# Third set first: the input projection's B columns move ahead of C and h, and VectorE sums their two sample rows

## The chip, the cores and the metric

The kernel runs on the 8 cores of one Trainium2 chip. Four of them (the odd ones) do the work, each for a quarter of the prompt's 256 tokens and two of the eight samples; the others only hold VectorE busy with a loop of memsets. Everything is float32. The metric is the device time of the slowest core in microseconds.

## What is computed

One step of a hybrid decoder layer for a prompt and for eight samples:

```python
xn = rms_norm(hp, norm_pre_mix)
q, k, v, gb, gc, hc = split_proj(xn @ w_in)        # 1024, 256, 256, 1024, 1024, 1024 columns
a = swa_prompt(q, k, v, sink, bias, mask)          # window 128; samples: swa_sample with the caches
u = gc * hc
c = gb * causal_conv(u_ext, conv_w, L)             # depthwise, width 3
mix = concatenate([a, c]) @ w_out
hp = hp + rms_norm(mix, norm_post_mix)
hp = hp + rms_norm(swiglu(rms_norm(hp, norm_pre_ffn), w_gate, w_up, w_down), norm_post_ffn)
```

## The kernel before, in words

**Rows and groups.** A core has 64 prompt tokens, two samples (NS = 2), two halo tokens, and 128 previous tokens for keys and values. They are cut into groups of 32: A and B hold the 64 own tokens, C the two samples and the halo (then padding), and four PREV groups the window ahead. A matmul takes 32 rows of one group as its stationary side, and 128 x n weights as the moving side; the four column quarters ("quads") of a set go to the four 32-row quarters of one PSUM bank.

**Sets and chunks.** The weights are a list of sets in a fixed order (line 61): S_Q, S_KV, S_C, S_H, S_B, S_OUT, then three pairs of gate and up (S_FF ...), then S_DOWN. Each set is a row of chunks of up to 1 MB, one or more slices of the 2048-long contraction: S_Q has chunks 0 to 7, S_KV 8 to 11, the next three sets 12 to 19, 20 to 27 and 28 to 35 (two slices of 256 columns a quad in each chunk), S_OUT 36 to 51, S_FF from 52. The SP queue streams them through a ring of 14 slots (line 351), in pairs of 2 MB; before it issues a pair it waits until TensorE has used the chunks that lie in those slots (`chunk_used`) and until VectorE has summed them, where it sums any (`summed`, line 346).

**TensorE** goes through the chunks in order (`products`, L633; L628 for keys and values). Behind fixed chunks, the constants E_..., it does a piece of the attention or the conv: E_KVT = 13 turns keys and values (L547), E_S = 15 makes the scores (L747), E_SD = 18 those of the samples (L759; waits for `s_out`, as it writes the scores' banks), E_P = 21 turns the probabilities (L768, L773; waits for `probs_ready`), E_PV = 25 (L784), E_PD = 27 and E_PVD = 29 (L808) the products with the values, E_UT = 31 turns u, E_BT = 37 turns B. `region_free` has the waits at the first slice of a set, for the banks that it takes over.

**VectorE** runs its own list in order: the scaled and turned x, a copy of the turned key cache (L921), a copy of the new key (L925), the scores plus bias (L930), their maximum and minimum (`minus_max`, L852 to L854), the same for the samples (L939), the normalising (`normalise`, L858 to L860), the copies of the attention (L951, L955), the product of C and h (`zu`, L960), the conv (L976 to L979), its product with B (L984), and the norms. GpSimd fills the bias in the meantime: it asks for the transfers, copies the conv state (L392), adds the mask to the bias (L396) and copies u's last columns out (L407).

**Summed chunks.** In S_OUT and later sets group C, of which only the two samples matter, isn't given to TensorE on every other chunk. VectorE multiplies such a chunk's weights (128 x 2048) by each sample's x, one value for each partition, and adds them up in two tiles `part` (L887 for the first, L890 for the rest, in `sums`). At the end of the set TensorE adds both tiles to the bank of C with a matmul against `fold` (`folded_in`, L593), which sums over the partitions. `SUMMED_K` lists the slices.

## Time and profile before

| | us |
|---|---|
| median of 3 runs | 510.93 (510.76 to 510.96) |
| the profiled execution, its own time | 510.84 |
| span of its slowest core (core 3) | 509.1 |
| spans of the other working cores (1, 5, 7) | 507.0, 508.8, 507.5 |
| TensorE matmul busy | 487.4 (96%) |
| VectorE busy | 323.4 (64%) |
| ScalarE, GpSimd busy | 49.7, 15.2 |

The times of all rows count from the first instruction of core 3. "Busy" of TensorE is pipelined matmuls laid over one another. A matmul in float32 appears as two instructions. A set of 256 columns takes 24 matmuls (48 instructions) for each chunk.

### The profile page before, as it was taken

How to read it: one execution, taken by the hardware profiler on the slowest of the kernel's cores; microseconds unless marked ns; L12 is line 12 of the kernel's file. 1: busy time of each engine (PE TensorE's matmuls, PEld its weight loads, DVE VectorE, ACT ScalarE, POOL GpSimd, SP SyncE). 2: the span in 40 equal slices, each digit the busy share in tenths (PEclk: the TensorE clock that was granted, in tenths of full speed). 3: DMA queues.
4: the chain of work that ended last, by engine and by line, in shares of the span. 5: the costliest groups of instructions: out<-in, count | busy, mean ns of one | idle time of the engine just before them, and what ended most of it. 6: DMA issues, size and time to landing. Idle time of an engine off the chain costs nothing.

```text
span 509.1 us, 11493 instructions; the slowest of 8 cores (446.8 to 509.1 us)
## 1 busy us (share of the span) xinstructions
PE 487.4 (96%) x5351; PEld 187.3 (37%) x5351; DVE 323.4 (64%) x234; ACT 49.7 (10%) x129; POOL 15.2 (3%) x29
## 2 busy tenths in 40 slices
PE   3969999999999999999999999999999999999995
PEld 3534346575643233233233332334343333322222
DVE  1003003411389147948969948969879799999943
ACT  3012000500020023010001010001000010000002
POOL 3000122000100000000000000000000000000000
PEclk9989999999999999999999999999999999999998
DMA  7999999989999997999999999999999999999951
GB/s 276 424 426 425 333 337 426 428 351 339 337 366 413 430 395 279 427 431 426 426 427 429 425 429 423 426 425 423 421 426 429 427 426 426 427 426 429 426 245 62
DMA packets 16367, 199.48 MB, mean 392 GB/s; under 512 B 2043, under 2 KB 2253, under 8 KB 3392
## 3 DMA queue, kind: packets, MB, share of 16 engines
q1 hardware_dynamic: 15120, 195.57, 93.2%
q0 software_dynamic: 1056, 2.96, 1.6%
q8 instruction: 42, 0.69, 0.5%
q10 hardware_dynamic: 144, 0.22, 0.1%
q14 instruction: 5, 0.04, 0.0%
HBM read 197.24 MB, written 1.50 MB: 390 GB/s over the span
## 4 chain that ended last, share of the span: by engine, by line
PE 75%; DMA 10%; DVE 7%; issue 6%; SPq 1%; ACT 0%
PE ps L633 62%; DMA ring<-in_weights 10%; DVE part_b L890 7%; PE ps L628 5%; PE ps L593 3%; PE ps L547 2%; SPq L351 1%; PE ps L784 0%; PE ps L768 0%; PE ps L773 0%; PE ps L604 0%; PE ps L747 0%; DVE y_sb L1029 0%; SPq L305 0%; DVE zg L875 0%
## 5 line engine op out<-in xcount | busy, mean ns | idle before, releaser
L633 PE MATMUL ps<-ring,xf 128*32 128x512 f32 (+1 forms) x1976 | 197.3, 557 | 0.0
L633 PEld LDWEIGHTS ps<-ring,xf 128*32 128x32 f32 x1976 | 63.4, 110 | 127.4 <-issue 127.4
L633 PE MATMUL ps<-ring,h_op 128*32 128x512 f32 x896 | 98.9, 593 | 3.2 <-DMA ring<-in_weights 3.2
L633 PE MATMUL ps<-ring,xt 128*32 128x256 f32 x1536 | 88.7, 388 | 5.0 <-DMA ring<-in_weights 5.0
L890 DVE SCALAR_TENSOR_TENSOR part_b<-ring,h_op,part_b 128x2048 f32<-128x2048 f32 x38 | 86.2, 2347 | 0.1
L890 DVE SCALAR_TENSOR_TENSOR part_a<-ring,xf,part_a 128x2048 f32<-128x2048 f32 (+1 forms) x36 | 75.3, 2167 | 0.0
L890 DVE SCALAR_TENSOR_TENSOR part_b<-ring,xf,part_b 128x2048 f32<-128x2048 f32 (+1 forms) x34 | 70.9, 2156 | 0.0
L633 PEld LDWEIGHTS ps<-ring,xt 128*32 128x32 f32 x1536 | 49.5, 112 | 40.6 <-DMA ring<-in_weights 6.0
L633 PEld LDWEIGHTS ps<-ring,h_op 128*32 128x32 f32 x896 | 27.9, 110 | 71.7 <-issue 60.1
L633 PE MATMUL ps<-ring,mix 128*32 128x512 f32 x336 | 37.0, 593 | 0.0
L628 PE MATMUL ps<-ring,xt 128*32 128x512 f32 x224 | 28.1, 595 | 0.0
L896 DVE TENSOR_TENSOR xt<-ps,const 128x512 f32<-128x512 f32 x7 | 4.6, 686 | 34.3 <-PE ps L547 34.2
L890 DVE SCALAR_TENSOR_TENSOR part_a<-ring,mix,part_a 128x2048 f32<-128x2048 f32 x10 | 22.8, 2348 | 0.1
L1012 DVE SCALAR_TENSOR_TENSOR gated<-ps,rstd,gated 128x512 f32<-128x512 f32 (+1 forms) x9 | 6.4, 706 | 22.4 <-ACT gated L533 22.2
L875 DVE TENSOR_TENSOR zg<-ps,gain 128x512 f32<-128x512 f32 x6 | 4.1, 689 | 25.2 <-ACT junk L421 25.2
L633 PEld LDWEIGHTS ps<-ring,mix 128*32 128x32 f32 x336 | 10.6, 110 | 23.3 <-issue 23.1
L925 DVE COPY kd<-kv_sb 128x4 f32<-128x4 f32 x1 | 0.2, 171 | 26.8 <-ACT kv_sb L475 26.8
L536 ACT ACTIVATE h_op<-ps 128x512 f32<-128x512 f32 (+1 forms) x9 | 4.7, 560 | 117.9 <-PE ps L547 117.9
L421 ACT ACTIVATE junk<-ps 128x512 f32<-128x512 f32 x6 | 3.6, 594 | 121.4 <-PE ps L633 121.4
L628 PEld LDWEIGHTS ps<-ring,xt 128*32 128x32 f32 x224 | 8.1, 109 | 17.8 <-issue 17.8
L1019 DVE SCALAR_TENSOR_TENSOR gated<-ps,rstd,gated 128x512 f32<-128x512 f32 (+1 forms) x9 | 6.2, 703 | 11.8 <-PE ps L593 11.6
L533 ACT ACTIVATE gated<-ps,rstd 128x512 f32<-128x512 f32 (+1 forms) x9 | 5.9, 652 | 76.1 <-PE ps L633 63.7
(141 smaller groups left out, 180.0 us busy)
## 6 DMA issues: line engine op xcount, KB each, us to landing
ring<-in_weights SPq DMA_DIRECT2D x76, 2048.0 KB, 15.2
ring<-in_narrow SPq DMA_DIRECT2D x16, 1536.0 KB, 12.2
ring<-in_weights SPq DMA_DIRECT2D x8, 1024.0 KB, 15.1
x_q<-in_x_in SPq DMA_DIRECT2D x1, 1024.0 KB, 19.1
x_q<-in_x_in SPq DMA_DIRECT2D x1, 768.0 KB, 5.2
bias<-bias_rows POOLq DMA_DIRECT2D x2, 384.0 KB, 12.1
gain<-in_gains POOLq DMA_DIRECT2D x1, 768.0 KB, 22.0
out_y_q<-y_sb SPq DMA_DIRECT2D x3, 256.0 KB, 2.0
```

The lines of the kernel that those rows point to most:

```text
L351: sp.dma_start(ring[:, at:at + size], rows[i // 2, :, from_:from_ + size]).then_inc(landed[c % RING], 16)
L533: nc.scalar.activation(gated[:, g, 0:n], acc(S_FF + 2 * i, g), ACT.Sigmoid, scale=scale_of(N_HP, g)).then_inc(sig_ready, 1)
L536: nc.scalar.activation(by_tile(h_op[:, H_TILE[i]:H_TILE[i + 1], GN * g:GN * g + GN], n // P), by_quad(ps[:, H_BANK[g], 0:n], n // P), ACT. ...
L547: return nc.tensor.transpose(out, in_, ident[0:n, 0:n])
L593: mm = nc.tensor.matmul(acc(s, C)[GN * j:GN * j + GN], fold[:, GN * t:GN * t + GN], part[(s - S_OUT) % 2][t][:, j * n:j * n + n], start=Fa ...
L628: mm = nc.tensor.matmul(acc(s_, g), operand(s_, g, k), slot_of(c)[:, at:at + 2 * KV], start=k == 0, stop=k == last)
L633: mm = nc.tensor.matmul(acc(s_, g)[GN * j:GN * j + GN], operand(s_, g, k), slot_of(c)[:, at:at + n], start=opens, stop=k == last and not ( ...
L875: nc.vector.tensor_tensor(zg[:, g], acc(s_, g), gain[:, which], ALU.mult).then_inc(zg_ready, 1)
L890: nc.vector.scalar_tensor_tensor(out=into, in0=slot_of(c), scalar=x, in1=into, op0=ALU.mult, op1=ALU.add).then_inc(summed, 1)
L896: return nc.vector.tensor_tensor(by_tile(xt[:, :, GN * g_at:GN * g_at + GN], SUBS), by_quad(ps[:, bank], SUBS), gains_.unsqueeze(3).broadc ...
L1012: nc.vector.scalar_tensor_tensor(out=gated[:, g, 0:n], in0=acc(S_FF + 2 * i, g), scalar=scale_of(N_HP, g), in1=gated[:, g, 0:n], op0=ALU.m ...
L1019: nc.vector.scalar_tensor_tensor(out=gated[:, g, 0:n], in0=acc(S_FF + 2 * i + 1, g), scalar=scale_of(N_HP, g), in1=gated[:, g, 0:n], op0=A ...
```

## The change

B's set goes from the fifth to the third place, C and h go one back. On all eight chunks of B's set, VectorE sums the samples' products; TensorE does groups A and B only, and folds the sums into C's bank (which this opens) behind chunk 23. VectorE does chunks 12 to 17 behind the copy of the key cache, chunk 18 behind the copy of the new key, chunk 19 behind the scores' minus-max. ScalarE's copies of the set's result change places accordingly. The conv's steps come later: VectorE's product of C and h stands behind its sums of S_OUT's chunks 37, 39 and 41, u is turned behind chunk 37 instead of 31, and B behind 31 instead of 37. The halo rows of B, which group C also held, aren't summed, as nothing uses them.

```diff
@@ -58,7 +58,7 @@
 ROW = D // QUADS
 SUBS = ROW // P
-S_Q, S_KV, S_C, S_H, S_B, S_OUT, S_FF = range(7)
+S_Q, S_KV, S_B, S_C, S_H, S_OUT, S_FF = range(7)
 FF_WIDTHS = [512, 512, 384]
 S_DOWN = S_FF + 2 * len(FF_WIDTHS)
 SETS = S_DOWN + 1
@@ -76,11 +76,11 @@
 NARROW = [c for c in range(CHUNKS) if WIDTH[SET_OF[c]] * QUADS * PER[SET_OF[c]] < SLOT]
 WIDE = [c for c in range(CHUNKS) if c not in NARROW]
 LEADS = [c for c in range(CHUNKS) if c % 2 == 0 or c < SINGLE_FIRST or c >= CHUNKS - SINGLE_LAST]
-SUMMED_K = {S_OUT: range(1, 12, 2), S_DOWN: range(1, 40, 2)}
+SUMMED_K = {S_B: range(DEPTH[S_B] // PER[S_B]), S_OUT: range(1, 12, 2), S_DOWN: range(1, 40, 2)}
 for s in range(S_FF, S_DOWN):
     SUMMED_K[s] = range(1, 14, 2)
 SUMMED_K[S_FF] = range(SKEW, 15, 2)
-SUMMED = [FIRST[s] + k for s in range(S_OUT, SETS) for k in SUMMED_K[s]]
+SUMMED = [FIRST[s] + k for s in sorted(SUMMED_K) for k in SUMMED_K[s]]
 H_TILE = [sum(FF_WIDTHS[:i]) * QUADS // P for i in range(len(FF_WIDTHS) + 1)]
 V_PRE_MIX, V_CONV = 0, KT
@@ -123,6 +123,9 @@
         over_prevs = e + len(OWNS) * ROW * 4
         x_q, e = place("x_q", [P, GROUPS, ROW], e)
         part_a0, _ = place("part_a0", [P, SLOT], over_prevs)
+        part_z0, over = place("part_z0", [P, QUADS * WIDTH[S_B]], over_prevs)
+        part_z1, over = place("part_z1", [P, QUADS * WIDTH[S_B]], over)
+        assert over <= e
         mix, e = place("mix", [P, KT, 3 * GN], e)
         kc, e = place("kc", [P, NS, KV], e)
@@ -185,7 +188,8 @@
         hp, late = place("hp", [P, 3, ROW], late)
         h_op, late = place("h_op", [P, FT, 3 * GN], late)
         part_b0, late = place("part_b0", [P, SLOT], late)
-        part = ((part_a0, part_a1), (part_b0, part_b1))
+        part = {s: (part_a0, part_a1) if (s - S_OUT) % 2 == 0 else (part_b0, part_b1) for s in range(S_OUT, SETS)}
+        part[S_B] = part_z0, part_z1
         ps = ctx.enter_context(nc.psum_tensor("ps", [P, 8, 512], F32))
         vec = const[:, K_VEC:K_VEC + NVEC]
...
@@ -278,7 +282,9 @@
             if g == C and S_FF <= s < S_DOWN:
                 engine.wait_ge(folded, s - S_OUT + 1)
-            elif g == C or s == S_KV:
+            elif g == C and s == S_B:
+                engine.wait_ge(z_folded, 1)
+            elif g == C or s in (S_KV, S_B):
                 engine.wait_ge(chunk_used, FIRST[s + 1])
             else:
                 engine.wait_ge(early_done, 2 * (s - (s > S_KV)) + (B if s < S_OUT else g) + 1)
@@ -298,7 +304,7 @@
         def summed_by(c):
-            return NS * sum(1 for i in SUMMED if i <= c)
+            return NS * sum(PER[SET_OF[i]] for i in SUMMED if i <= c)
         def working(engine):
@@ -313,7 +319,8 @@
         ASK_PREV, ASK_KC = 5, 2
         E_PREV, E_REL, E_KC = 6, 7, 8
-        E_QT, E_KVT, E_S, E_SD, E_P, E_PV, E_PD, E_PVD, E_UT, E_BT = 9, 13, 15, 18, 21, 25, 27, 29, 31, 37
+        E_QT, E_KVT, E_S, E_SD, E_P, E_PV, E_PD, E_PVD, E_UT, E_BT = 9, 13, 15, 18, 21, 25, 27, 29, 37, 31
+        E_ZF = 23
         E_HP, LAG = FIRST[S_FF] + SKEW, 2
         N_OWN, N_PREV, N_MIX, N_HP, N_Y = range(5)
@@ -482,9 +489,9 @@
                 for t in range(NT):
                     nc.scalar.activation(s[:, t], s[:, t], ACT.Exp, bias=nmax[:, t:t + 1], accum_out=den[:, t:t + 1])
                 nc.scalar.activation(esk[:], esk[:], ACT.Exp).then_inc(exp_done, 1)
-                for g in OWNS:
-                    done(act, S_C, g)
-                    nc.scalar.activation(zc[:, g], acc(S_C, g), ACT.Identity, scale=x_scale(g)).then_inc(zc_ready, 1)
+                for g in (A, B):
+                    done(act, S_B, g)
+                    nc.scalar.activation(zb[:, g], acc(S_B, g), ACT.Identity, scale=x_scale(g)).then_inc(zb_ready, 1)
                 act.wait_ge(nmax_ready, 2)
                 for i in range(NS):
                     for g in range(KVH):
@@ -495,6 +502,11 @@
                     act.wait_ge(prev_probs_t, i + 1)
                     nc.scalar.activation(p_prev[:, 4 * i:4 * i + 4].rearrange("p t n -> p (t n)"),
                                          ps[:, PP_BANK + i], ACT.Copy).then_inc(prev_probs_out, 1)
+                done(act, S_B, C)
+                nc.scalar.activation(zb[:, C], acc(S_B, C), ACT.Identity, scale=x_scale(C)).then_inc(zb_ready, 1)
+                for g in OWNS:
+                    done(act, S_C, g)
+                    nc.scalar.activation(zc[:, g], acc(S_C, g), ACT.Identity, scale=x_scale(g)).then_inc(zc_ready, 1)
                 act.wait_ge(u_t, 1)
                 for i, g in enumerate((A, B)):
                     n = 2 * P
@@ -505,9 +517,6 @@
                 rest = by_quad(ps[:, 5, 0:2 * P], 2)
                 nc.scalar.activation(by_tile(u[:, :, 0:HALO], 2), rest[:, :, :, NS:NS + HALO], ACT.Copy).then_inc(u_ready, 1)
                 nc.scalar.activation(by_tile(u[:, :, HALO + OWN + HALO:UW:TAPS], 2), rest[:, :, :, 0:NS], ACT.Copy).then_inc(u_ready, 1)
-                for g in OWNS:
-                    done(act, S_B, g)
-                    nc.scalar.activation(zb[:, g], acc(S_B, g), ACT.Identity, scale=x_scale(g)).then_inc(zb_ready, 1)
                 load_table(ACT.Sqrt)
                 square_of_sums(S_OUT, N_MIX, A)
@@ -555,19 +564,18 @@
                         pe.wait_ge(root_ready, ROOTS[N_PREV])
                     if g in PREVS:
                         pe.wait_ge(xp_ready, g - C)
+                elif s == S_B:
+                    pe.wait_ge(zq_ready, 3)
                 elif s == S_C:
-                    pe.wait_ge(zq_ready, 3)
+                    pe.wait_ge(zkv_ready, 2)
                 elif s == S_H:
-                    pe.wait_ge(zkv_ready, 2)
-                elif s == S_B:
-                    pe.wait_ge(zc_ready, 3)
+                    pe.wait_ge(zb_ready, 3)
                 elif s == S_OUT:
                     pe.wait_ge(zu_ready, 3)
                     pe.wait_ge(pv_out, 2)
                     if g == C:
                         pe.wait_ge(pvd_out, 1)
                         pe.wait_ge(filled, 3)
-                        pe.wait_ge(zb_ready, 3)
                 elif s == S_FF:
                     pe.wait_ge(xf_ready, g + 1)
                 elif s == S_FF + 1:
@@ -583,17 +591,17 @@
                 of = xt if s < S_OUT else mix if s == S_OUT else xf if s < S_DOWN else h_op
                 return of[:, k, GN * g:GN * g + GN]
-            def folded_in(s, closes):
+            def folded_in(s, closes, opens=False):
                 n = WIDTH[s]
                 pe.wait_ge(filled, 5)
-                pe.wait_ge(summed, summed_by(FIRST[s + 1]))
+                pe.wait_ge(summed, summed_by(FIRST[s + 1] - 1))
                 for t in range(NS):
                     for j in range(QUADS):
                         mm = nc.tensor.matmul(acc(s, C)[GN * j:GN * j + GN], fold[:, GN * t:GN * t + GN],
-                                              part[(s - S_OUT) % 2][t][:, j * n:j * n + n],
-                                              start=False, stop=closes and t == NS - 1)
-                mm.then_inc(folded, 1)
+                                              part[s][t][:, j * n:j * n + n],
+                                              start=opens and t == 0, stop=closes and t == NS - 1)
+                mm.then_inc(z_folded if s == S_B else folded, 1)
             def sum_squares(norm, bank, g=None):
@@ -633,7 +641,10 @@
                             mm = nc.tensor.matmul(acc(s_, g)[GN * j:GN * j + GN], operand(s_, g, k), slot_of(c)[:, at:at + n],
                                                   start=opens, stop=k == last and not (g == C and S_FF <= s_ < S_DOWN),
                                                           skip_group_check=shared)
-                        if k == last and g < C and s_ != S_KV:
+                        if k == last and s_ == S_B:
+                            if g == A:
+                                mm.then_inc(early_done, 2)
+                        elif k == last and g < C and s_ != S_KV:
                             mm.then_inc(early_done, 1)
                 if groups[-1] >= C:
                     mm.then_inc(chunk_used, 1)
@@ -729,6 +740,8 @@
                                 mm = turned(ps[:, 4 + g // 2, at:at + P], zq[:, g, P * i:P * i + P])
                             if g:
                                 mm.then_inc(q_t, 1)
+                    if c == E_ZF:
+                        folded_in(S_B, True, opens=True)
                     if c == E_KVT:
                         pe.wait_ge(kcache_out, 1)
                         pe.wait_ge(zkv_ready, 2)
@@ -876,19 +889,22 @@
             def sums(s_, ks):
-                of = mix if s_ == S_OUT else xf if s_ < S_DOWN else h_op
+                of = xt if s_ < S_OUT else mix if s_ == S_OUT else xf if s_ < S_DOWN else h_op
                 n = WIDTH[s_] * QUADS
                 for k in ks:
                     c = FIRST[s_] + k
                     dve.wait_ge(landed[lead_of(c) % RING], landed_by(c))
-                    for t in range(NS):
-                        into, x = part[(s_ - S_OUT) % 2][t][:, 0:n], of[:, k, OWN + t:OWN + t + 1]
-                        if k == SUMMED_K[s_][0]:
-                            nc.vector.tensor_scalar(into, slot_of(c), x, None, ALU.mult).then_inc(summed, 1)
-                        else:
-                            dve.wait_ge(summed, summed_by(c) - NS + t - 1)
-                            nc.vector.scalar_tensor_tensor(out=into, in0=slot_of(c), scalar=x, in1=into,
-                                                           op0=ALU.mult, op1=ALU.add).then_inc(summed, 1)
+                    at = summed_by(c) - NS * PER[s_]
+                    for i in range(PER[s_]):
+                        rows = slot_of(c)[:, i * n:i * n + n]
+                        for t in range(NS):
+                            into, x = part[s_][t][:, 0:n], of[:, k * PER[s_] + i, OWN + t:OWN + t + 1]
+                            if k == SUMMED_K[s_][0] and i == 0:
+                                nc.vector.tensor_scalar(into, rows, x, None, ALU.mult).then_inc(summed, 1)
+                            else:
+                                dve.wait_ge(summed, at + NS * i + t - 1)
+                                nc.vector.scalar_tensor_tensor(out=into, in0=rows, scalar=x, in1=into,
+                                                               op0=ALU.mult, op1=ALU.add).then_inc(summed, 1)
             def scaled_gains(bank, g_at):
@@ -921,9 +937,11 @@
                 nc.vector.tensor_copy(kd[:, :, :, 0:WINDOW].rearrange("p t s n -> p (t s) n"),
                                       ps[:, KC_BANK, 0:KVT * NS * P].rearrange("p (a n) -> p a n", n=P)).then_inc(kcache_out, 1)
+                sums(S_B, range(6))
                 dve.wait_ge(kv_out, 1)
                 nc.vector.tensor_copy(kd[:, :, :, WINDOW], kv_sb[:, :, KEYS:T]).then_inc(k_new, 1)
+                sums(S_B, (6,))
                 dve.wait_ge(bias_ready, 1)
                 for g in range(KVH):
                     dve.wait_ge(scores_done, g + 1)
@@ -933,6 +951,7 @@
                 dve.wait_ge(s_out, KVH)
                 minus_max(s[:], nmax[:], nsink[:], sink[:], esk[:])
+                sums(S_B, (7,))
                 dve.wait_ge(dec_done, 1)
                 for odd in range(2):
                     for i in range(NS):
@@ -954,11 +973,6 @@
                     dve.wait_ge(pv_done, i + 1)
                     nc.vector.tensor_copy(mix[:, GROUP * i:GROUP * i + GROUP, 0:OWN],
                                           ps[:, PV_BANK + i, 0:GROUP * OWN].rearrange("p (j n) -> p j n", n=OWN)).then_inc(pv_out, 1)
-                for g in OWNS:
-                    done(dve, S_H, g)
-                    dve.wait_ge(zc_ready, g + 1)
-                    nc.vector.scalar_tensor_tensor(out=zu[:, g], in0=acc(S_H, g), scalar=x_scale(g), in1=zc[:, g],
-                                                   op0=ALU.mult, op1=ALU.mult).then_inc(zu_ready, 1)
                 dve.wait_ge(pd_done, 1)
                 nc.vector.tensor_copy(pd_t[:], ps[:, PD_BANK, 0:NS * HEADS]).then_inc(pd_out, 1)
                 nc.vector.tensor_copy(pd_own[:], ps[0:1, PDO_BANK, 0:NS * HEADS]).then_inc(pd_out, 1)
@@ -967,7 +981,13 @@
                                       ps[:, PVD_BANK, 0:NS * AT].rearrange("p (a s j) -> p a s j", s=NS, j=GROUP)).then_inc(pvd_out, 1)
                 dve.wait_ge(pvd_out, 1)
-                sums(S_OUT, (1,))
+                dve.wait_ge(z_folded, 1)
+                sums(S_OUT, (1, 3, 5))
+                for g in OWNS:
+                    done(dve, S_H, g)
+                    dve.wait_ge(zc_ready, g + 1)
+                    nc.vector.scalar_tensor_tensor(out=zu[:, g], in0=acc(S_H, g), scalar=x_scale(g), in1=zc[:, g],
+                                                   op0=ALU.mult, op1=ALU.mult).then_inc(zu_ready, 1)
                 def taps(r):
                     return over(vec[:, V_CONV + r * CT:V_CONV + r * CT + CT], UN)
@@ -977,7 +997,6 @@
                 for r in range(1, TAPS):
                     own.link(nc.vector.tensor_tensor(conv_tap[:], u[:, :, r:r + UN], taps(r), ALU.mult))
                     own.link(nc.vector.tensor_tensor(conv_acc[:], conv_acc[:], conv_tap[:], ALU.add))
-                sums(S_OUT, (3, 5))
                 dve.wait_ge(b_t, 1)
                 for i, g in enumerate((A, B)):
                     n = 2 * P
@@ -1084,7 +1103,7 @@
     out = np.asarray(w_out)[0]
     out = np.concatenate([out[0:HEADS * HEAD].reshape(HEADS, HEAD, D)[heads].reshape(HEADS * HEAD, D), out[HEADS * HEAD:]])
     gate, up = np.asarray(w_gate)[0], np.asarray(w_up)[0]
-    parts = [q, w[:, edge[0]:edge[1]], c, x, b, out]
+    parts = [q, w[:, edge[0]:edge[1]], b, c, x, out]
     at = 0
     for n in FF_WIDTHS:
         parts += [gate[:, at:at + QUADS * n], up[:, at:at + QUADS * n]]
```

## Rows read from the trace of the kernel before

**Rows 1.** The page's row of bytes in 40 slices of 12.7 us.
```profile
GB/s 276 424 426 425 333 337 426 428 351 339 337 366 413 430 395 279 427 431 426 426 427 429 425 429 423 426 425 423 421 426 429 427 426 426 427 426 429 426 245 62
```

**Rows 2.** Windows: busy us of PE, PEld, DVE, ACT, POOL, granted clock, DMA share, GB/s.
```profile
110.00:115.00 5.00, 5.00 (x100) 3.03 (x96) 0.00 (x0) 0.00 (x0) 0.00 (x0) 1.00 0.76 249
...
195.00:200.00 5.00, 5.00 (x53) 1.46 (x48) 4.90 (x4) 2.13 (x7) 0.00 (x0) 1.00 0.47 138
```

**Rows 3.** The chain of waits near its end: start, us, what.
```profile
462.16 27.58 DMA ring<-in_weights
```

**Rows 4.** The chain of waits from 83 to 187 us, TensorE's pieces.
```profile
83.46 1.60 PE ps L747 x16
85.06 7.91 PE ps L633 x144
92.97 0.98 PE ps L759 x16
93.94 7.91 PE ps L633 x144
101.85 1.98 PE ps L768 x16
...
105.72 10.50 PE ps L633 x192
...
118.25 5.32 PE ps L633 x96
...
130.80 5.32 PE ps L633 x96
...
136.93 14.79 PE ps L633 x232
...
184.95 1.72 PE ps L593 x16
```

**Rows 5.** Timeline of VectorE: start, us, line, operation, idle before it.
```profile
50.80 0.69 DVE L921 COPY kd<-ps 128x512 f32<-128x512 f32 x1 [7.17 <-PE ps L547]
...
84.41 1.95 DVE L930 TENSOR_TENSOR s<-ps,bias 128x384 f32<-128x384 f32 x4 [5.97 <-PE ps L747]
...
88.38 0.17 DVE L854 TENSOR_TENSOR esk<-nmax,sink 128x8 f32<-128x8 f32 x1
93.99 1.41 DVE L939 TENSOR_TENSOR sd<-ps,bias_d 4x258 f32<-4x258 f32 x4 [5.45 <-PE ps L759]
...
97.38 1.76 DVE L860 TENSOR_TENSOR s<-s,den 128x1536 f32<-128x1536 f32 x1
...
123.20 1.38 DVE L960 SCALAR_TENSOR_TENSOR zu<-ps,rstd,zc 128x256 f32<-128x256 f32 x3 [4.48 <-PE ps L633]
```

**Rows 6.** Groups of VectorE by form: count, busy us, mean ns of one.
```profile
L890 DVE SCALAR_TENSOR_TENSOR part_b<-ring,h_op,part_b 128x2048 f32<-128x2048 f32 x38 | 86.2, 2347 | 0.1
...
L890 DVE SCALAR_TENSOR_TENSOR part_a<-ring,xf,part_a 128x1536 f32<-128x1536 f32 x12 | 20.8, 1813 | 0.0
...
L887 DVE TENSOR_SCALAR part_a<-ring,mix 128x2048 f32<-128x2048 f32 x2 | 2.5, 1284 | 0.0
```

**Rows 7.** Timeline of GpSimd.
```profile
63.20 0.22 POOL L392 COPY u<-state_sb 128x32 f32<-128x32 f32 x1
73.72 3.47 POOL L396 TENSOR_TENSOR bias<-bias,mask 128x1536 f32<-128x1536 f32 x1 [10.29 <-DMA bias<-bias_rows]
...
137.62 0.81 POOL L407 COPY u_last<-u 128x64 f32<-128x64 f32 x1 [58.31 <-ACT u L507]
```

**Rows 8.** Timeline of VectorE, its first product of the conv.
```profile
137.59 0.74 DVE L976 TENSOR_TENSOR conv_acc<-u,const 128x560 f32<-128x560 f32 x1 [4.04 <-ACT u L507]
```

**Rows 9.** Timeline of TensorE, chunks 5 and 6.
```profile
27.62 2.80 PE L633 MATMUL ps<-ring,xt 128*32 128x256 f32 x48 [2.89 <-DMA ring<-in_weights]
32.53 4.48 PE L633 MATMUL ps<-ring,xt 128*32 128x256 f32 x48 [2.11 <-DMA ring<-in_weights]
```

**Rows 10.** Windows, the stretch of the second of these chunks.
```profile
34.00:36.00 2.00, 2.00 (x25) 0.97 (x20) 0.00 (x0) 0.00 (x0) 0.00 (x0) 0.50 0.98 418
```

More of the change, by code:

```diff
@@ L195, in build_program @@
         chunk_used, early_done = sem("chunk_used"), sem("early_done")
-        summed, folded = sem("summed"), sem("folded")
+        summed, folded, z_folded = sem("summed"), sem("folded"), sem("z_folded")
         x_in_own, x_in_prev, const_in, gain_in = sem("x_in_own"), sem("x_in_prev"), sem("const_in"), sem("gain_in")
```

## The prediction

> **What bounds the kernel now.** I read the page first, for the stream of weights. It moves 421 to 431 GB/s in every slice from the 17th to the 38th and 279 to 413 in several slices before [rows 1]. The windows sharpen that: 249 GB/s at 110 to 115 us, when the ring is full and the queue waits for TensorE, 138 GB/s at 195 to 200 us for the same reason [rows 2]. So after about 200 us the queue is never short of free slots, and the last chunks are bound by it: the piece that the chain waits for at the end was issued at 462.16 us and took 27.58 us to land [rows 3]. Before 200 us the clock of everything is TensorE. The chain of waits shows it without a gap from 72 to 200 us, matmul groups with the small attention pieces between them [rows 4]. A shift of TensorE before 200 us moves the moment at which the slots come free, and with it the whole stream behind it, one for one. The question is therefore what TensorE gains or loses between 72 us (chunk 12, the third set) and 147 us (chunk 36).
>
> VectorE is nearly idle there: 50.80 us a copy, then nothing larger than a copy of four columns until the scores at 84.41 us [rows 5]. That idle time is what the change wants to use. But TensorE has gates in the stretch that VectorE opens: the decode scores (after chunk 18) want the biased scores out of their banks, the turned probabilities (after chunk 21) want the normalised ones. At present the first gate opens at 84.41 + 1.95 = 86.36 us for a piece that starts at 92.97, the second at 97.38 + 1.76 = 99.14 us for one that starts at 101.85 [rows 4, 5]. The slack is 6.6 and 2.7 us.
>
> **The change, part by part.**
>
> Removed on TensorE: the C group of 16 slices x 4 quads, 64 matmuls in 128 instructions of 256 columns. 192 such take 10.50 us [rows 4], 54.7 ns each, so 128 give -7.0 us: 0.875 us for each of the eight chunks, all on the path.
>
> Added on TensorE: a fold of 8 matmuls, 16 instructions of 256 columns. The present fold has 16 of 512 columns in 1.72 us [rows 4]; half of it is +0.87 us, behind chunk 23.
>
> Added on VectorE: 32 instructions of 1024 elements, the first 2 plain multiplications, 30 multiply-adds. A multiply-add of 2048 takes 86.2/38 = 2.268 us of busy time, one of 1536 20.8/12 = 1.733 [rows 6]; the same step once more gives 1.198 for 1024. By proportion to the longer form it would be 1.134, by the mean durations, overlap and all, 2347 - 2 x (2347 - 1813) = 1.28. I take 1.198, the line through both rows. A multiplication of 2048 takes 1.284 [rows 6], so about 0.7 for 1024.
>
> *Where they stand.* The first six chunks come directly behind the copy that ends at 51.49 us [rows 5]. Chunks 12 to 17 should be in the ring by then: it holds 14, and TensorE has used eight. 2 x 0.7 + 22 x 1.198 = 27.8 us end at 79.3 us. Chunk 18 (4 x 1.198 = 4.8 us) follows and ends at 84.2 us, ahead of the scores, which TensorE would make from 83.46 - 4 x 0.875 = 80.0 us on. The scores' adds would start at 84.3 us, as now. But this is without GpSimd.
>
> *GpSimd.* It adds the mask to the bias in one instruction of 3.47 us at 73.72 us, in VectorE's now empty time [rows 7]. VectorE would then be in the midst of multiply-adds that read two tensors from SBUF. The trace has one meeting of that kind: GpSimd's copy of 128x64 starts at 137.62 us, 0.03 us behind VectorE's product of u and the taps (0.74 us), and takes 0.81 us, ending at 138.43, 0.10 us behind that product. Its copy of 128x32 takes 0.22 us while VectorE is idle [rows 7, 8]. The two do not read side by side. So either VectorE stands still for the 3.47 us, or GpSimd waits until VectorE pauses and the scores' adds, which need the bias, wait for it: in both cases they start about 3.5 us later, at 87.8 us. The bounds are 0 (GpSimd's other forms do not block) and 4.7 (it also waits for one instruction of 1.2). I take 3.5. The Trainium skill states the mechanism (SBUF — State Buffer, Who interferes with whom): a VectorE instruction with two SBUF inputs contends with a GpSimd instruction that reads SBUF, and the later one waits for the whole of the earlier. By that rule the sum is the same as the one from the rows here.
>
> *First gate.* The scores are out at 87.8 + 1.95 = 89.7 us. TensorE, seven chunks shorter, arrives at 92.97 - 6.1 = 86.8 us and waits 2.9 us.
>
> *Second gate.* The minus-max ends 4.14 us after the adds begin (84.41 to 88.38 + 0.17 now [rows 5]), at 91.9; the sums of chunk 19 run to 96.7; from there the decode path and the normalising take what they take now, 93.99 to 99.14 = 5.15 us, so 101.9 us, 102.0 for TensorE. TensorE comes there at 89.8 + 0.98 + 1.75 + 2 x 2.64 = 97.8 us and waits 4.2 us. It stands at 102.0 where it stood at 101.85: **the whole 7.0 us are spent**, by two waits of together 7.1 us. Without GpSimd's 3.5 us the gate would open at 98.5, 3.7 us behind TensorE's arrival at 94.8.
>
> *The clock.* In this trace TensorE idles 2.89 us, works 2.80 us on a chunk, idles 2.11 us, and needs 4.48 us for the next same chunk; the granted clock of 34 to 36 us is 0.50, the lower level of 1.2 GHz [rows 9, 10]. The price is 1.68 us. The new waits, 2.9 and 4.2 us with 8 us of work between, are of that size or longer. If the first lowers the clock, the second gate hides it. If the second does, +1.7 us are on the path. Between 0 and 1.7 I take 1.7, since the waits are the longer ones, and the slowest of four working cores counts.
>
> *The product C times h.* The S_OUT set now waits, at its first chunk 36, for VectorE's three products of the set that has just ended; before, they were needed two chunks later and only ScalarE's copy of the C group was near. VectorE's three run from 123.20 to 124.58 us, 1.0 us past the end of the matmuls that they wait for (118.25 + 5.32 = 123.57 [rows 4, 5]); with the signal +1.2 us. Bounds: 0.6 (one product of 0.48 us after the last matmul and a signal) and 1.5 (all three behind it). VectorE's sums of chunks 37, 39 and 41 are now ahead of those products: 2 x 1.28 + 4 x 2.27 = 11.6 us [rows 6], from behind the last attention piece (ends at 130.80 now, near 132 then) to about 144, while the set ends 1.0 us behind 136.93 + 10.5 = 147.4 [rows 4]; if that cover of 4 us went, the wait would grow by what is missing.
>
> *Costless.* The conv comes later: u is turned behind chunk 37, then VectorE has five instructions like the 0.74 us product of [rows 8] and three shorter ones, some 6 us with the copies ahead. Chunks 38 to 43 hide that, three pairs of 24 + 16 instructions at 107 ns (the fold's, [rows 4]), 12.9 us, before the first use at chunk 44; without that cover it would cost its 6 us. Turning B moves to chunk 31 and is the same work. ScalarE's copies only change places. The queue: slots of the third set are now also held by VectorE, the last pair (18, 19) until 96.7 us where TensorE freed it near 96.6. The SP queue issues no more and no other transfers. GpSimd's later transfers may slip by as much as its bias add does; the first user of one is the piece that ends at 130.80 us [rows 4].
>
> **Sum**, against the profiled execution's own 510.84 us (span 509.1, median of the runs 510.93): -7.0 + 0.87 + 7.1 + 1.2 + 1.7 = +3.9, so 514.7 us. The dearest uncertain sizes are the multiply-add (26 of them ahead of the gates, -1.7 or +2.1 us) and the clock.
>
> **Rivals.**
> (1) *GpSimd blocks, the clock holds:* 513.0 us. For it: TensorE's idle of 2.89 us was followed by a chunk at full speed [rows 9].
> (2) *GpSimd does not block, the clock falls:* -7.0 + 0.87 + 3.7 + 1.2 + 1.7 = +0.5, 511.3 us, no change. For it: a single small copy is my only evidence for the blocking, and it is that of GpSimd by VectorE, not the reverse.
> (3) *The other side: VectorE's idle time carries the sums,* nothing blocks and the one wait of 3.7 us leaves the clock alone: -7.0 + 0.87 + 3.7 + 1.2 = -1.2, 509.6 us, faster. Its place is the second gate; it decides from where the two waits together stay under 3.9 us. Against it: VectorE alone already opens that gate 3.7 us late.
> (4) *The change does not move the end,* because the stream of weights is the bound all through: 510.9 us. Against it stand the 138 and 249 GB/s [rows 2].
>
> **Chances.** Forecast 0.55 (its own range 513.4 to 516.2), rival 1 0.18, rival 2 0.12, rival 3 0.10, rival 4 and the rest 0.05. A measurement of this kernel tells about 0.2% (1.0 us) from no change. Faster is rival 3: 0.10. Within 0.2% are rival 2 and most of 4: 0.15. Slower: 0.75. The range has to leave out no more than rival 3 and some of the tails: from 511.0, which takes in rivals 1 and 2, to 516.2, forecast plus most of the dearer multiply-add.
>
> **What would show it.** In the changed profile: 256-column matmuls of the third set at 1.75 us a chunk; a timeline of VectorE full from 51.5 us with either a hole of about 3.5 us beside GpSimd's bias add or that add stretched to the end of chunk 18's sums; idle before L759's and L768's matmuls of 2.9 and 4.2 us; a granted clock under 1.00 near 102 us; 1.2 us of idle before chunk 36. I am wrong if the bias add takes 3.47 us with VectorE undisturbed beside it, if the multiply-add of 1024 is far from 1.2 us, or if TensorE's shift at 200 us is not that of the end.

## The result

The change makes the kernel slower: 513.64 us (median of 4 runs, 513.46 to 513.83) against 510.85, a ratio of 1.0065 with a 95% interval of 1.0051 to 1.0079 (the two medians by themselves give +2.8 us, the ratio +3.3, its interval +2.6 to +4.0). The profiled execution took 513.55 us; its slowest core is core 5, span 511.5 us (508.8 before; cores 1, 3 and 7: 508.0, 510.0 and 508.3).

TensorE of core 5, from chunk 12 to chunk 36 (timeline; the part in brackets is the idle time before a piece and what ended it):

```profile
71.79 3.63 PE L641 MATMUL ps<-ring,xt 128*32 128x256 f32 x62
...
79.48 1.67 PE L760 MATMUL ps<-kv_sb,q_rev 64*128 64x192 f32 x16
81.08 5.39 PE L641 MATMUL ps<-ring,xt 128*32 128x256 f32 x96
88.90 1.05 PE L772 MATMUL ps<-kd,q_dec 64*4 64x129 f32 x16 [2.43 <-DVE s L948]
89.87 7.11 PE L641 MATMUL ps<-ring,xt 128*32 128x256 f32 x128
100.94 3.10 PE L781 MATMUL ps<-const,s 128*128 128x128 f32 x16 [3.95 <-DVE s L873]
103.96 2.52 PE L786 MATMUL ps<-const,s 128*64 128x128 f32 x16
106.41 5.39 PE L641 MATMUL ps<-ring,xt 128*32 128x256 f32 x96
111.61 1.05 PE L601 MATMUL ps<-part_z,fold 128*32 128x256 f32 x16
...
138.48 10.57 PE L641 MATMUL ps<-ring,xt 128*32 128x256 f32 x192
150.05 4.50 PE L641 MATMUL ps<-ring,mix 128*32 128x512 f32 x40 [1.00 <-issue]
```

Three chunks that took 7.91 us [rows 4] now take 5.32, counted like those rows from start to start (80.91 to 86.23 us in the kernel with both repairs below, where nothing waits behind them; a piece's own length of 5.39 overlaps what follows it). Then come the waits that the chain of before did not have: 2.43 us ahead of the samples' scores, 3.95 us ahead of the turned probabilities, both ended by VectorE's writes of `s`, and 1.00 us ahead of chunk 36. The last is put down to "issue"; the experiment on chunk 36 shows what it was. From start to start the probabilities' 32 instructions take 5.47 us (100.94 to 106.41) where they took 3.87 (101.85 to 105.72 in [rows 4]).

VectorE and GpSimd of the same core (timelines):

```profile
50.34 0.69 DVE L937 COPY kd<-ps 128x512 f32<-128x512 f32 x1 [7.17 <-PE ps L556]
50.95 1.41 DVE L903 TENSOR_SCALAR part_z<-ring,xt 128x1024 f32<-128x1024 f32 x2
52.27 26.40 DVE L906 SCALAR_TENSOR_TENSOR part_z<-ring,xt,part_z 128x1024 f32<-128x1024 f32 x22
78.58 0.20 DVE L942 COPY kd<-kv_sb 128x4 f32<-128x4 f32 x1
78.67 4.86 DVE L906 SCALAR_TENSOR_TENSOR part_z<-ring,xt,part_z 128x1024 f32<-128x1024 f32 x4
86.89 1.95 DVE L948 TENSOR_TENSOR s<-ps,bias 128x384 f32<-128x384 f32 x4 [3.35 <-POOL bias L403]
```

```profile
62.37 16.38 POOL L399 COPY u<-state_sb 128x32 f32<-128x32 f32 x1
78.93 7.93 POOL L403 TENSOR_TENSOR bias<-bias,mask 128x1536 f32<-128x1536 f32 x1 [0.18 <-POOL u L399]
```

GpSimd's copy of 128x32, 0.22 us before [rows 7], takes 16.38 us. It ends at 78.75, when VectorE makes the one short copy between its sums. The bias add behind it starts at 78.93, when VectorE sums again (from 78.67), and VectorE's next instruction has to wait 3.35 us behind these sums for it, nearly all of the add's own 3.47 us. On core 3 it went the other way:

```profile
76.92 0.20 DVE L942 COPY kd<-kv_sb 128x4 f32<-128x4 f32 x1
77.01 8.06 DVE L906 SCALAR_TENSOR_TENSOR part_z<-ring,xt,part_z 128x1024 f32<-128x1024 f32 x4
85.00 1.93 DVE L948 TENSOR_TENSOR s<-ps,bias 128x384 f32<-128x384 f32 x4
```

```profile
61.36 15.74 POOL L399 COPY u<-state_sb 128x32 f32<-128x32 f32 x1
77.27 4.34 POOL L403 TENSOR_TENSOR bias<-bias,mask 128x1536 f32<-128x1536 f32 x1 [0.18 <-POOL u L399]
```

Here the add takes 4.34 us and VectorE's four instructions 8.06 instead of 4.86. The first two of the four, each by itself in the timeline, show where the add ran:

```profile
77.01 1.27 DVE L906 SCALAR_TENSOR_TENSOR part_z<-ring,xt,part_z 128x1024 f32<-128x1024 f32 x1
78.21 4.48 DVE L906 SCALAR_TENSOR_TENSOR part_z<-ring,xt,part_z 128x1024 f32<-128x1024 f32 x1
```

The first keeps its length, the second takes 3.21 us more. So the add waited for one multiply-add and ran ahead of the second, not in the short pause, which had gone by. On cores 1 and 7 it went as on core 3. On core 5 the add began equally late, 0.26 us behind the first multiply-add, and all four ran before it; why is not shown. The loser changes, the price hardly does: the scores' adds begin 36.55 us behind the copy of L937 on core 5, 36.31 on core 3.

The granted clock around the second gate on core 5 (windows: busy us of PE, PEld, DVE, ACT and POOL, then the clock, the DMA share and GB/s):

```profile
96.00:98.00 2.00, 0.99 (x20) 0.33 (x12) 1.97 (x5) 0.00 (x0) 0.00 (x0) 1.00 1.04 435
98.00:100.00 2.00, 0.00 (x0) 0.00 (x0) 1.86 (x6) 1.19 (x7) 0.00 (x0) 1.00 1.01 425
100.00:102.00 2.00, 1.06 (x8) 1.06 (x9) 0.88 (x1) 2.00 (x12) 0.00 (x0) 0.93 1.03 438
102.00:104.00 2.00, 2.00 (x11) 1.77 (x10) 1.57 (x3) 0.69 (x2) 0.00 (x0) 0.50 0.98 418
```

TensorE works 0.99 us of the first window and none of the second; then its clock falls to 0.50, the 1.2 GHz level, while the probabilities are turned. On core 1 (and alike on 7) it was at 0.54 from 90 to 92 us, behind the first gate: chunks 19 to 21 took longer, and the second wait was 2.27 us instead of 3.95.

```profile
87.97 8.80 PE L641 MATMUL ps<-ring,xt 128*32 128x256 f32 x128
99.03 2.05 PE L781 MATMUL ps<-const,s 128*128 128x128 f32 x16 [2.27 <-DVE s L873]
```

From the start of chunk 12 to that of chunk 36 core 5 takes 150.05 - 71.79 = 78.26 us. Every working core of before takes 74.99 (core 3: 147.24 - 72.25). That is +3.27 us, and what lies behind is nearly unchanged. From chunk 36 to the sum of squares near 201 us, where the conv now runs, core 3 took 54.13 us before and core 5 takes 54.16 now; from there to the end of the span it is 307.8 us before and 307.3 after on core 5, 307.7 and 307.8 on core 3.

### The profile page after: what moved, and what is told of

Same layout as the page of the kernel before. It is cut to its first block, busy times and chain, and to the rows that moved or that the text cites. A ratio compares the mean times of both kernels' runs of the same rounds, so it can differ in the third digit from the quotient of the medians.

```text
span 511.5 us, 11322 instructions; the slowest of 8 cores (446.4 to 511.5 us)
## 1 busy us (share of the span) xinstructions
PE 483.2 (94%) x5239; PEld 185.2 (36%) x5239; DVE 360.3 (70%) x266; ACT 49.8 (10%) x129; POOL 35.8 (7%) x29
## 4 chain that ended last, share of the span: by engine, by line
PE 63%; DMA 11%; DVE 10%; issue 8%; POOL 5%; SPq 1%; ACT 0%; POOLq 0%
PE ps L641 57%; DMA ring<-in_weights 10%; DVE part_b L906 7%; POOL u L399 3%; PE ps L601 3%; PE ps L556 2%; POOL bias L403 2%; DMA bias_rows<-bias_sb 1%; DVE part_z L906 1%; SPq L358 1%; PE ps L781 1%; PE ps L786 0%; PE ps L797 0%; DVE s L948 0%; DVE s L873 0%
## 5 line engine op out<-in xcount | busy, mean ns | idle before, releaser
L641 PE MATMUL ps<-ring,xt 128*32 128x256 f32 x1408 | 81.9, 388 | 4.5 <-DMA ring<-in_weights 4.5
L641 PEld LDWEIGHTS ps<-ring,xt 128*32 128x32 f32 x1408 | 45.1, 112 | 37.1 <-DMA ring<-in_weights 5.4
L906 DVE SCALAR_TENSOR_TENSOR part_z<-ring,xt,part_z 128x1024 f32<-128x1024 f32 x30 | 36.1, 1279 | 0.0
L399 POOL COPY u<-state_sb 128x32 f32<-128x32 f32 x1 | 16.4, 16383 | 0.0
L636 PEld LDWEIGHTS ps<-ring,xt 128*32 128x32 f32 x224 | 8.1, 109 | 17.8 <-issue 17.8
```

The lines of the kernel that those rows point to most:

```text
L399: nc.gpsimd.tensor_copy(slots, state_sb[:]).then_inc(state_ready, 1)
L636: mm = nc.tensor.matmul(acc(s_, g), operand(s_, g, k), slot_of(c)[:, at:at + 2 * KV], start=k == 0, stop=k == last)
L641: mm = nc.tensor.matmul(acc(s_, g)[GN * j:GN * j + GN], operand(s_, g, k), slot_of(c)[:, at:at + n], start=opens, stop=k == last and not ( ...
L906: nc.vector.scalar_tensor_tensor(out=into, in0=rows, scalar=x, in1=into, op0=ALU.mult, op1=ALU.add).then_inc(summed, 1)
```

## Experiments

All start from the changed kernel, which stands at 1.0065 of before. Each ratio is against runs of before made beside it: 510.42 us beside the kernels without the add, with the mask's add on VectorE, with the wait moved and with the order alone, 510.80 beside the other three. "Path" is chunk 12's start to chunk 36's, 74.99 us before and 76.4 to 78.3 after.

**GpSimd's add left out.** The output then lacks the mask on the keys ahead of the prompt; the timing is what is wanted here.

```diff
-                nc.gpsimd.tensor_tensor(bias[:], bias[:], each(mask[:], NT), ALU.add).then_inc(bias_ready, 1)
+                nc.gpsimd.memset(unused2[:], 0.0).then_inc(bias_ready, 1)
```

> The changed kernel without the mask's add (the output leaves out the mask on the keys ahead of the prompt). Nothing of GpSimd but a copy of 128x32 reads SBUF while VectorE sums. Theory: VectorE's scores come 3.2 to 3.5 us earlier, the first gate has no wait left, the second one of about 3 us instead of 2.2 + 3.9; 510.4 us, or 508.8 if the granted clock holds. Rival (GpSimd costs nothing): 513.6 us as the changed kernel. GpSimd's copy of 128x32 should still be stretched from 0.2 to some 15 us.

Measured: 510.64 us, ratio 1.0006 (0.9998 to 1.0015). VectorE and TensorE of core 3 (timelines):

```profile
50.27 0.69 DVE L938 COPY kd<-ps 128x512 f32<-128x512 f32 x1 [7.17 <-PE ps L557]
...
83.38 1.94 DVE L949 TENSOR_TENSOR s<-ps,bias 128x384 f32<-128x384 f32 x4
```

```profile
86.33 1.05 PE L773 MATMUL ps<-kd,q_dec 64*4 64x129 f32 x16
87.30 7.11 PE L642 MATMUL ps<-ring,xt 128*32 128x256 f32 x128
97.42 3.58 PE L782 MATMUL ps<-const,s 128*128 128x128 f32 x16 [3.00 <-DVE s L874]
```

The scores' adds begin 33.11 us behind the copy, 3.2 to 3.4 less than in the changed kernel; the first gate has no wait, the second 3.00 us, the path is 74.79 (74.68 to 74.83 on the four cores). The clock fell at the second gate here too: the probabilities took 5.34 to 5.49 us instead of 3.87. GpSimd's add costs the whole change 3 us. VectorE alone is late too, but only at the second gate. GpSimd's copy is still stretched (16.02 us).

**The mask's add on VectorE.**

```diff
                 sums(S_B, (6,))
-                dve.wait_ge(bias_ready, 1)
+                dve.wait_ge(mask_in, 16)
+                dve.wait_ge(hankel_in, 16 * HPT)
+                nc.vector.tensor_tensor(bias[:], bias[:], each(mask[:], NT), ALU.add).then_inc(bias_ready, 1)
+                dve.wait_ge(bias_ready, 1)
```

> The changed kernel with the mask's add taken from GpSimd and given to VectorE, one instruction of 128x1536, behind its sums of chunk 18. The changed kernel took 513.6 us. Theory (GpSimd's add holds VectorE back by its own 3.2 to 3.5 us): that hold goes and VectorE pays about 1.8 us for the add itself (its product of 128x1536 takes 1.76), so both gates open 1.5 us earlier, 512.1 us; 510.5 where the clock then holds at the second gate. Rival (VectorE alone is late, GpSimd costs nothing): the add comes on top, 515.4 us.

Measured: 512.65 us, ratio 1.0058 (1.0043 to 1.0074): 0.4 us less in the ratio than the changed kernel, whose interval it overlaps, where 1.5 was expected. The rival's 515.4 us lies outside the interval, and so does the theory's 512.1. The timeline of core 3 tells why:

```profile
85.59 1.05 PE L769 MATMUL ps<-kd,q_dec 64*4 64x129 f32 x16 [0.77 <-DVE s L948]
86.57 7.11 PE L638 MATMUL ps<-ring,xt 128*32 128x256 f32 x128
97.63 3.78 PE L778 MATMUL ps<-const,s 128*128 128x128 f32 x16 [3.95 <-DVE s L870]
101.34 2.76 PE L783 MATMUL ps<-const,s 128*64 128x128 f32 x16
104.03 5.39 PE L638 MATMUL ps<-ring,xt 128*32 128x256 f32 x96
```

The gates do open 1.4 us earlier (97.63 us where the changed kernel's core 3, with chunk 12 at the same 70.14 us, has 99.04). But the wait at the second is as long as before, TensorE being earlier too, and the probabilities take 104.03 - 97.63 = 6.40 us, 2.5 more than their 3.87, where the changed kernel lost 1.5 on this core. Most of the gain at the gate went into the clock. On the four cores the probabilities take 6.70, 6.40, 6.20 and 5.48 us, and the path is 76.6 to 77.8. The add on VectorE took 1.75 us and the gates opened earlier by the rest of GpSimd's hold, as the theory has it; that the clock would then take more than it had is what the expectation missed.

**32 idle matmuls ahead of the second gate.** The clock's share by itself:

```diff
                     if c == E_P:
+                        for i in range(8):
+                            for j in range(QUADS):
+                                nc.tensor.matmul(ps[GN * j:GN * j + GN, 1, 0:256], xt[:, 0, 0:GN], const[:, 0:256],
+                                                 start=True, stop=True)
```

> The changed kernel with 32 matmuls of 256 columns into a bank that nobody reads, on TensorE ahead of its wait at the second gate. They take 3.4 us of a wait of 4, do nothing and change no other engine. Theory (1.6 to 2.5 us of the loss is the granted clock, which falls in that wait): the turned probabilities take 3.9 us instead of 5.5 and the time falls by about 1.5 us to 512.1, though TensorE does more. Rival (the clock costs nothing): 513.6 us, or more by what the filler overruns.

Measured: 512.41 us, ratio 1.0039 (1.0025 to 1.0053). TensorE does 64 more instructions and the kernel is 1.2 us faster in the median, 1.3 in the ratio, whose interval just touches that of the changed kernel; the traces are the firmer evidence. Core 3 (timeline):

```profile
94.88 3.64 PE L779 MATMUL ps<-const,xt 128*32 128x256 f32 x64
99.01 2.05 PE L784 MATMUL ps<-const,s 128*128 128x128 f32 x16 [0.50 <-DVE s L876]
101.00 1.96 PE L789 MATMUL ps<-const,s 128*64 128x128 f32 x16
102.89 5.39 PE L641 MATMUL ps<-ring,xt 128*32 128x256 f32 x96
```

The gate opens at the same time (99.04 in the changed kernel), the probabilities take 3.88 us at a granted clock of 1.00, and the path is 76.4 us on all four cores, where the changed kernel's cores 3 and 5 took 77.86 and 78.26. So 1.45 and 1.6 us were the clock (5.33 and 5.47 us for the probabilities, less 3.88); the rest on core 5 is its longer first wait, 2.43 us for 2.18. It agrees with the Trainium skill (TensorE: Matmul & The Clock Gate, What's actually happening), by which the lower clock is the default and activity releases it.

**The wait before chunk 36.**

```diff
                 elif s == S_OUT:
-                    pe.wait_ge(zu_ready, 3)
+                    pe.wait_ge(zc_ready, 3)
                     pe.wait_ge(pv_out, 2)
                     if g == C:
+                        pe.wait_ge(zu_ready, 3)
```

> The changed kernel with TensorE's wait for the three products of C and h moved from the first group of chunk 36 to its group C, the only one whose bank they read from. Theory (that wait is 1.0 us on the path): 1.0 us of idle before chunk 36 becomes 0.2 before its group C, 512.8 us. Rival (the lost time is only at the attention's gates): 513.6 us.

Measured: 512.76 us, ratio 1.0050 (1.0037 to 1.0063), 0.8 us under the changed kernel with an interval that overlaps its own. The idle time ahead of chunk 36 is gone; on core 3 it starts 10.38 us behind chunk 32 (138.47 to 148.85) instead of 11.57. So the 1 us put down to "issue" was the wait for the products of C and h.

**The order alone.** B's set third, the conv late, but TensorE computes group C and nothing is summed:

```diff
-SUMMED_K = {S_B: range(DEPTH[S_B] // PER[S_B]), S_OUT: range(1, 12, 2), S_DOWN: range(1, 40, 2)}
+SUMMED_K = {S_OUT: range(1, 12, 2), S_DOWN: range(1, 40, 2)}
...
-                    if c == E_ZF:
-                        folded_in(S_B, True, opens=True)
...
-                sums(S_B, range(6))
...
-                sums(S_B, (6,))
...
-                sums(S_B, (7,))
```

> The new order of the sets and of the conv alone: TensorE does group C of B's set as before, nothing is summed there and no fold added. Theory: only the wait before chunk 36 is left, before's 510.9 + 1.0 = 511.9 us, and GpSimd's copy and add take their 0.2 and 3.5 us again. Rival (the later conv or the longer hold of slots costs as well): over 512.5 us; or nothing, 510.9, if the wait before chunk 36 is hidden by the stream of weights.

Measured: 511.99 us, ratio 1.0032 (1.0021 to 1.0043). The path is 76.18 us on all four cores, +1.19 and no other wait. The time's 1.6 us over before holds that within its interval (1.1 to 2.2); the later conv, which lies behind the path, costs nothing: from chunk 36 to the sum of squares it is 54.16 us on core 3, 54.13 before. GpSimd's instructions are back at their own length (timeline of core 3):

```profile
62.84 0.22 POOL L397 COPY u<-state_sb 128x32 f32<-128x32 f32 x1
73.12 3.47 POOL L401 TENSOR_TENSOR bias<-bias,mask 128x1536 f32<-128x1536 f32 x1 [10.06 <-DMA bias<-bias_rows]
```

**Chunks 18 and 19 summed behind the probabilities.**

```diff
                 nc.vector.tensor_copy(kd[:, :, :, WINDOW], kv_sb[:, :, KEYS:T]).then_inc(k_new, 1)
-                sums(S_B, (6,))
...
-                sums(S_B, (7,))
...
                 normalise(s[:], den[:], esk[:], KEYS)
+                sums(S_B, (6, 7))
```

> The changed kernel with VectorE's sums of chunks 18 and 19 moved behind the normalising of the probabilities; nothing else. Theory (the 7.0 us were spent at the two gates, because 9.6 us of sums and GpSimd's add lay ahead of them): GpSimd gets its add in the pause behind chunk 17, both gates open ahead of TensorE, the granted clock stays 1.00 from 80 to 110 us, and only the fold (0.9) and the wait before chunk 36 (1.2) are paid: before's 510.4 to 510.9 - 4.9 = 505.5 to 506.0 us. Rival (the stream of weights sets the end, whatever TensorE gains): within 1 us of before. Rival (the sums only move their lateness to the fold behind chunk 23 or to the slots of chunks 32 and 33): a wait of some us there, 508 or more.

Measured: 506.30 us, ratio 0.9911 (0.9895 to 0.9928). Core 3, VectorE and GpSimd (timelines), then TensorE:

```profile
52.74 26.39 DVE L906 SCALAR_TENSOR_TENSOR part_z<-ring,xt,part_z 128x1024 f32<-128x1024 f32 x22
79.06 0.19 DVE L942 COPY kd<-kv_sb 128x4 f32<-128x4 f32 x1
82.88 1.95 DVE L947 TENSOR_TENSOR s<-ps,bias 128x384 f32<-128x384 f32 x4 [3.63 <-POOL bias L403]
...
93.04 9.65 DVE L906 SCALAR_TENSOR_TENSOR part_z<-ring,xt,part_z 128x1024 f32<-128x1024 f32 x8
```

```profile
79.40 3.45 POOL L403 TENSOR_TENSOR bias<-bias,mask 128x1536 f32<-128x1536 f32 x1 [0.17 <-POOL u L399]
```

```profile
86.87 1.05 PE L772 MATMUL ps<-kd,q_dec 64*4 64x129 f32 x16
87.85 7.11 PE L641 MATMUL ps<-ring,xt 128*32 128x256 f32 x128
94.90 2.05 PE L781 MATMUL ps<-const,s 128*128 128x128 f32 x16
96.88 1.96 PE L786 MATMUL ps<-const,s 128*64 128x128 f32 x16
98.77 5.39 PE L641 MATMUL ps<-ring,xt 128*32 128x256 f32 x96
103.97 1.05 PE L601 MATMUL ps<-part_z,fold 128*32 128x256 f32 x16
```

GpSimd's add runs in VectorE's pause, both gates are open when TensorE arrives, the clock does not fall, and the fold at 103.97 us finds the sums done at 102.69. The path is 70.14 us, 4.85 less than before's; the time fell by 4.5, a little less than the 4.9 expected.

**Both repairs together.** The late sums and the wait at group C.

> Both together: the sums of chunks 18 and 19 behind the normalising, and the wait for the products of C and h only ahead of chunk 36's group C. Theory: 1.0 us less than with the sums moved alone, 504.5 to 505.1 us, faster than both kernels. Rival (one for one ends somewhere, as the stream has a floor): the same time as with the sums moved alone.

Measured: 504.89 us, ratio 0.9892 (0.9875 to 0.9910), 5.5 us under before by the ratio and the fastest kernel of the study; the intervals of this and the last overlap, the paths don't: 68.95 against 70.14 us. The 68.95 us are 6.04 under before's path, and the span from the sum of squares near 195 us to the end is 502.4 - 194.7 = 307.7 us on core 3, before's.

## Why the prediction came out as it did

The forecast was 514.7 us, +3.9; measured +2.8, or +3.3 by the ratio. The direction and the mechanism held. The number alone would not show it: the median of 513.64 us lies nearer to rival 1 (the clock holds, 513.0) than to the forecast. What decides between them is the granted clock of 0.50 at 102 to 104 us on core 5. The terms on core 5 were:

| term | forecast | measured | from |
|---|---|---|---|
| C group off TensorE | -7.0 | -6.9 | three chunks in 5.32 instead of 7.91 us |
| fold | +0.87 | +0.87 | 111.61 to 112.48 us |
| two gates | +7.1 | +6.5 | 88.90 - 86.40, 100.94 - 96.91 |
| clock | +1.7 | +1.6 | 5.47 us for 3.87 |
| wait before chunk 36 | +1.2 | +1.2 | 11.57 us for 10.38 |
| sum | +3.9 | +3.3 | path: 78.26 - 74.99 |

The gates are the start of the piece less the moment at which TensorE would have come: 81.08 + 5.32, and 89.87 + 7.04, the length of chunks 19 to 21 where nothing waits (87.21 to 94.25 us in the kernel with both repairs). The last two terms have their undisturbed lengths from there too.

**The stream and the shift.** Right. In before, the changed kernel and the seven others the path differs by up to 9 us; from the sum of squares to the end of the span it is 307.2 to 308.1 us on every working core. Rival 4 is refuted by the kernel at 504.89 us.

**VectorE's sums.** 1.198 us was taken for a multiply-add of 1024; 22 of them take 26.40 us, 1.20 each.

**GpSimd.** The block is real and works both ways, as the two cores show, and the copy of 0.22 us in [rows 7] was enough to see it coming. The Trainium skill's rule (SBUF — State Buffer, Who interferes with whom) names the pair rightly. That the later one waits for the whole of the earlier fits core 3, where the add waited for one multiply-add and the next one for the add; but on core 5 the add waited for four in a row, and the copy for more than ten on every core, and there the traces decide. Two details of this step were off. The bias add was priced as if it met the sums at 73.72 us; it never got there, as the copy ahead of it in GpSimd's order, which the sum left out, was itself stopped for 16 us. And the hold was 3.2 to 3.4 us, not 3.5. Neither changed the outcome: whichever of the two waited, the scores came later by about the length of the add. Rivals 2 and 3, without a block, are refuted by the kernel without the add, 3 us faster.

**The gates.** The term that was mis-sized: 6.5 us, not 7.1. The two waits together are the delay of the second gate's opening, and the forecast had that 0.6 us too late. It started VectorE's sums 0.1 us late, took 0.04 us too much for each plain multiplication, and 0.1 us too much for the hold on core 5 (0.3 on the others). Some 0.2 us more were rounded up ahead of the scores' adds, and 0.15 between these and the gate (14.05 us for 14.2). Its bounds counted 26 multiply-adds ahead of the gates; 30 lie ahead of the second, so they were a little narrow.

**The clock.** The size was about right (1.45 and 1.6 us for 1.7) where it fell at the second gate, on cores 3 and 5. On cores 1 and 7 of the same execution it fell behind the first gate, a chunk took longer there, and the second gate hid it, a case that the text named; their path is 76.4 us. That the slowest core decides is why the term counts in full. That one of the four has it was a choice in the forecast, not a reckoning, and 1.7 is no bound: the kernel with the mask's add on VectorE lost 2.8 us on core 1.

**From +3.3 of the path to +2.8 of the medians** (2.7 between the two profiled executions). The path of the slowest core is not the whole difference. Core 5 reaches chunk 12 0.1 us earlier than before and needs 0.5 us less behind 201 us. Besides, cores 1, 3 and 7 came to chunk 12 at 70.1 us, without the clock's early fall of [rows 9, 10]; core 5 had it.

**The conv, the other copies and the slots** cost nothing, as said: the order alone adds only the wait before chunk 36, and behind chunk 36 it is as fast as before.

## What to carry to other kernels

Work that goes from a full engine to an idle one has to be laid between that engine's deadlines, not merely into its idle time: the same 32 instructions cost 2.8 us or gained 4.5, depending on whether 9.6 us of them stood ahead of or behind the one result that TensorE waits for. Before filling an engine's idle time, look at what a third engine does in it, and for everything queued behind that instruction. A wait of TensorE costs its length and possibly the clock after it; measure both before pricing a repair by the wait alone.

## What the runs showed of the hardware

- VectorE's multiply-adds with two SBUF inputs, back to back, kept a GpSimd copy of 0.22 us waiting for some 16 us, over more than ten instructions, and it ended during VectorE's first short copy.
- GpSimd's add of 3.47 us, begun 0.26 us behind the first of four such multiply-adds, got its turn ahead of the second on core 3, which then took 4.48 us instead of 1.27. On core 5, begun equally late, it ran behind all four. What decides this is open.
- The same wait of 3.95 us at the second gate was followed by losses between 1.5 us (the changed kernel, core 3) and 2.8 us (the mask's add on VectorE, core 1), and a wait of 3.00 us (without the add) by 1.5 to 1.6. What sets the size within that is open; no run was made for it.
- Useless matmuls, 3.64 us of them in a wait of 3.95, kept the granted clock at 1.00: the probabilities behind them took 3.88 us, where they took 5.33 and 5.47 on cores 3 and 5 without them.
